# Order of turns, gate and up and down products within an item of the experts' loop, and the place of the gather

## The chip, the cores and the metric

The kernel runs on one core of a Trainium2 chip. The metric is the device time of one execution in microseconds, the lower the better. Engines are named as the profile names them: PE (matrix products, with PEld for its weight loads and PEldq or PEq for its sequencer), DVE (vector), ACT (scalar functions), POOL (general), SP (here only the issuer of transfers).

## What is computed

One layer of a streaming encoder over 512 prompt rows and 64 sample rows of width 1024, in float32: two kinds of attention in parallel, an output projection, and then a mixture of 64 experts of which each row takes six. The change touches the experts alone. Cut to that part:

```python
def moe_ffn(h, p):
    scores = jax.nn.sigmoid((h @ p['w_router']).astype(jnp.float32))
    ...
    _, eidx = lax.top_k(sel, TOP_K)                      # TOP_K = 6 of N_EXPERTS = 64
    wts = jnp.take_along_axis(scores, eidx, axis=-1)
    wts = wts / jnp.sum(wts, axis=-1, keepdims=True) * ROUTED_SCALE
    comb = jnp.sum((eidx[..., None] == jnp.arange(N_EXPERTS)) * wts[..., None], axis=-2)
    g = jnp.einsum('td,edf->tef', h, p['w_gate'])        # 1024 -> 256 per expert
    u = jnp.einsum('td,edf->tef', h, p['w_up'])
    a = jax.nn.silu(g) * u * comb[..., None].astype(h.dtype)
    routed = jnp.einsum('tef,efd->td', a, p['w_down'])   # 256 -> 1024
    shared = (jax.nn.silu(h @ p['w_sg']) * (h @ p['w_su'])) @ p['w_sd']
    return routed + shared
```

## The kernel before

The 576 x 6 pairs of row and expert are sorted by expert into items of 64 slots; an item holds rows of one expert only. The table `START` holds the first item of each expert, and every engine reads its loop bounds from it. In this input the loop has 90 items, one to three per expert. A gathered row of 1024 lies as two halves of 512 in two partitions, so an item's rows fill the 128 partitions of a buffer `HG` (two of them).

For item i the work passes through the engines like this:
- POOL gathers the rows by an indirect DMA into `HG[i % 2]` (`gather`, line 602; its copy of the index column is line 604, its DMA line 607). It scatters finished rows from `YO` in the same way (`scatter`, lines 612 and 615).
- ACT copies `HG` to `HGS` (`stage`, line 1468), and `HG` is free again.
- PE transposes `HGS` into bank 1 (`turn_in`, four transposes, line 1126). DVE copies bank 1 to `HGT` (line 1989), which has one buffer.
- PE forms gate and up from `HGT` into bank 0 (`gate_up`, line 1133, 16 products in the code, 32 records in the trace). The 64 slots are 64 columns of weights, and the two halves of the array work side by side.
- ACT applies SiLU to the gate half (line 1496), DVE multiplies by the up half into `AC` (line 1992).
- PE transposes `AC` into bank 2 (`turn_out`, line 1145), ACT copies it to `AE` (line 1494).
- PE forms the down products from `AE` into bank 3 (`down`, line 1140, 8 records), DVE copies them to `YO` (line 1983), POOL scatters them.

These steps are overlapped by hand over three items. In `item` (line 1147) PE's order is: gate and up of item i, turn-out of item i - 1, turn-in of item i + 1, down of item i - 1. Each step waits on semaphore counts: `hgt_ready`, `ac_ready`, `hg_staged`, `ae_ready`, `yo_ready`. There is no scheduler; the order of the code is the order of the engine.

`experts` (line 1172) is the body of a loop over turns of five experts (`NS = 5` buffers of weights, `GE`, `UE`, `DN`). For each expert PE waits once for its three loads (`exp_ld`, line 1177); further items of the same expert run in an inner loop (line 1181). At the head of a turn two bounds are read into registers (lines 1174, 1175); in the first item of an expert one more is read (line 1152). After four turns the loop ends, 16 records of shared-expert products follow (line 1189), and a second loop goes on. SP refills the weights: down weights of the expert four ahead once the previous expert's down products are done (line 403), gate and up weights of the expert five ahead once gate and up are done (lines 399, 400). An expert's weights are 3 MB.

Of the kernel before, what the change touches and what calls it, by code (L numbers as in the profile page):

```python
# [13 lines left out]
I32 = mybir.dt.int32  # L14
# [11 lines left out]
NT = TP // P + 1  # L26
# [6 lines left out]
TOPK, TOPG = 6, 4  # L33
# [4 lines left out]
ADA_FIRST = 4  # L38
SLOT = 64
NI = NE + T * TOPK // SLOT  # L40
IC = NI + 4
YK = 8
ON_PE = [(2, 1), (2, 1, 0), (2, 1, 0), (3, 2, 1, 0)]
NONE = 1 << 14
# [2 lines left out]
def build(nc, x_prompt, x_sample, cache_a_k, cache_a_v, cache_b_k, cache_b_v, c_prompt, c_sample, w_ada, b_ada,  # L47
# [3 lines left out]
    with ctx:  # L51
# [69 lines left out]
        NS = 5  # L121
# [57 lines left out]
        def rt(*shape, dt=F32):  # L179
            n = 1  # L180
            for s in shape:
                n *= s
            r0[0] += n
            assert r0[0] <= a_tmp
            return at(r0[0] - n, *shape, dt=dt)
# [31 lines left out]
        PLI = rt(NT, 8, dt=I32)  # L217
        COLF = rt(NT, 8)
        PLF = rt(NT, 8)
        RECI = rt(NT, 8, dt=I32)  # L220
        RECF = rt(NT, 8)
        ITEMS = rt(IC)
        PLACES = rt(SLOT)
        oh_base = r0[0]
# [138 lines left out]
        def _(sp):  # L363
# [98 lines left out]
            sp.wait_ge(scattered[0], (pairs + 2) * 16)  # L462
            sp.wait_ge(scattered[1], (pairs + 1) * 16)
            sp.wait_ge(gathered[0], (pairs + 2) * 16)
            sp.wait_ge(gathered[1], (pairs + 1) * 16)
            sp.wait_ge(hg_staged, pairs * 2 + 2)
            for t in range(NT):
                if t == 2:
# [13 lines left out]
        def _(pool):  # L482
# [119 lines left out]
            def gather(i, x, column):  # L602

                pool.tensor_copy(ICUR[:, x:x + 1], column).then_inc(cur_tok, 1)  # L604
                pool.wait_ge(cur_tok, i + 1)
                pool.sem_inc(pool_mark)
                pool.indirect_dma_start(HG[x], None, h2_halves, bass.IndirectOffsetOnAxis(ap=ICUR[:, x:x + 1], axis=0),  # L607
                                        bounds_check=2 * T - 1, oob_is_err=False).then_inc(gathered[x], 16)
# [15 lines left out]
                                        bounds_check=2 * T * YK - 1, oob_is_err=False).then_inc(scattered[x], 16)  # L624
            pool.wait_ge(hg_staged, 1)
            gather(2, 0, IDX[:, 0, 3:4])
            with pool.Fori(0, pairs) as g:
                for x in range(2):
                    i = g * 2 + x
                    pool.wait_ge(hg_staged, i + 2)  # L630
                    pool.sem_inc(pool_mark)
                    gather(i + 3, 1 - x, IDX[:, 0, bass.ds(i + 4, 1)])
                    pool.wait_ge(yo_ready, i + 2)
                    pool.sem_inc(pool_mark)
                    scatter(i, x)
# [1 line left out]
            pool.sem_inc(pool_mark)  # L637
            scatter(pairs * 2, 0)
            pool.wait_ge(gathered[0], (pairs + 2) * 16)
            pool.wait_ge(gathered[1], (pairs + 1) * 16)  # L640
            pool.sem_inc(pool_mark)

            for t in range(NT):
# [8 lines left out]
        def _(pe):  # L652
# [491 lines left out]

                pe.transpose(bank[2][:, 0:P], AC, IDENT).then_inc(at_done, 1)  # L1145

            def item(i, j, before, ahead=None):

                pe.wait_ge(hgt_ready, i + 1)
                pe.wait_ge(ac_ready, i + 1)  # L1150
                gate_up(j)
                after = pe.value_load(START[0:1, bass.ds(ahead, 1)], min_val=1, max_val=NI) if ahead is not None else None
                turn_out()
                pe.wait_ge(hg_staged, i + 2)
                pe.sem_inc(pe_mark)
                turn_in()
                pe.wait_ge(ae_ready, i + 1)
                pe.wait_ge(yo_ready, i + 1)
                pe.sem_inc(pe_mark)
                down(before)  # L1160
                return after
# [10 lines left out]
            def experts(e, count, turns):  # L1172

                lo = pe.value_load(START[0:1, bass.ds(e, 1)], min_val=0, max_val=NI - 1)
                hi = pe.value_load(START[0:1, bass.ds(e + 1, 1)], min_val=1, max_val=NI)
                for j in range(count):
                    pe.wait_ge(exp_ld[j], (turns + 1) * 48)
                    pe.sem_inc(pe_mark)
                    after = item(lo, j, (j + NS - 1) % NS, e + (j + 2) if j < count - 1 else None)
                    with pe.If_lt(pe.to_reg(lo + 1), pe.to_reg(hi)):  # L1180
                        with pe.Fori(lo + 1, hi) as i:
                            item(i, j, j)
                    lo, hi = hi, after
# [58 lines left out]
        def _(act):  # L1242
# [245 lines left out]
            with act.Fori(0, pairs) as g:  # L1488

                act.activation(CT[:, 0, 2:3], CT[:, 0, 3:4], ACT.Silu)  # L1490
                for x in range(2):
                    i = g * 2 + x
                    act.wait_ge(at_done, i + 1)
                    act.copy(AE.rearrange("p f s -> p (f s)"), bank[2][:, 0:P]).then_inc(ae_ready, 1)  # L1494
                    act.wait_ge(gu_done, i + 1)
                    act.activation(SI, bank[0][:, 0:P], ACT.Silu).then_inc(silu_done, 1)
                    act.wait_ge(hgt_done, i + 2)
                    stage(i + 2, x, (g + 2) * 16)

            act.wait_ge(at_done, pairs * 2 + 1)  # L1500
            act.copy(AE.rearrange("p f s -> p (f s)"), bank[2][:, 0:P]).then_inc(ae_ready, 1)
# [30 lines left out]
        def _(dve):  # L1532
# [452 lines left out]
            with dve.Fori(0, pairs) as g:  # L1985
                for x in range(2):
                    i = g * 2 + x
                    dve.wait_ge(hgt_done, i + 2)
                    dve.tensor_copy(hgt, bank[1][:, :]).then_inc(hgt_ready, 1)  # L1989
                    dve.wait_ge(silu_done, i + 1)  # L1990
                    dve.wait_ge(at_done, i + 1)
                    dve.tensor_tensor(AC, SI, bank[0][:, P:2 * P], ALU.mult).then_inc(ac_ready, 1)
                    out_rows(i, x, (g + 1) * 16)
# [76 lines left out]
```

## Time and profile before

| what | value |
|---|---|
| median of three runs | 1108.23 us (1107.69 to 1109.72) |
| profiled execution, span | 1107.3 us |
| PE busy, of the span | 1048.1 us (95%) |
| DVE, ACT, POOL busy | 397.4, 274.7, 296.4 us |
| bytes moved | 304.31 MB, mean 275 GB/s |
| expert stage on PE | from about 483 to 1054 us |

The page gives no time of the profiled execution beside its span; the runs' median stands 0.9 us above that span. A busy PE is not a PE at its peak: the ends of its matmuls are modelled, and two neighbours overlap in the record. So the distances between starts are what is to be read. Line 1133 is gate and up, 1126 turn-in, 1145 turn-out, 1140 down.

### The profile page before, as it was taken

How to read it: one execution, taken by the hardware profiler on the slowest of the kernel's cores; microseconds unless marked ns; L12 is line 12 of the kernel's file. 1: busy time of each engine (PE TensorE's matmuls, PEld its weight loads, DVE VectorE, ACT ScalarE, POOL GpSimd, SP SyncE). 2: the span in 40 equal slices, each digit the busy share in tenths (PEclk: the TensorE clock that was granted, in tenths of full speed). 3: DMA queues.
4: the chain of work that ended last, by engine and by line, in shares of the span. 5: the costliest groups of instructions: out<-in, count | busy, mean ns of one | idle time of the engine just before them, and what ended most of it. 6: DMA issues, size and time to landing. Idle time of an engine off the chain costs nothing.

```text
span 1107.3 us, 19313 instructions
## 1 busy us (share of the span) xinstructions
PE 1048.1 (95%) x6471; PEld 654.0 (59%) x6472; DVE 397.4 (36%) x951; ACT 274.7 (25%) x733; POOL 296.4 (27%) x500
## 2 busy tenths in 40 slices
PE   3999999999998999999999999999999999999994
PEld 1677755556666446766565656656656566666641
DVE  3633310665754227632222222222222222222257
ACT  3200003665754005021112111111111111111132
POOL 1000002003531000424343342333434334333412
PEclk9999999999999999999999999999999999999997
DMA  8822245006860008569989999999999999999982
GB/s 331 298 76 76 77 171 184 2 1 232 287 209 1 0 1 313 193 260 385 346 308 412 415 414 414 415 415 410 406 365 363 385 414 413 415 393 413 364 323 94
DMA packets 80436, 304.31 MB, mean 275 GB/s; under 512 B 13398, under 2 KB 15512, under 8 KB 62984
## 3 DMA queue, kind: packets, MB, share of 16 engines
q1 hardware_dynamic: 63480, 268.26, 62.1%
q0 software_dynamic: 16256, 33.08, 8.0%
q10 hardware_dynamic: 656, 2.36, 0.5%
q8 instruction: 30, 0.49, 0.2%
q14 instruction: 14, 0.11, 0.0%
HBM read 290.26 MB, written 33.82 MB: 293 GB/s over the span
## 4 chain that ended last, share of the span: by engine, by line
PE 59%; DMA 2%; DVE 2%; issue 1%; POOL 1%; ACT 1%; SPq 1%; ACTq 0%; POOLq 0%; DVEq 0%
PE bank L1133 27%; PE bank L1140 15%; PE bank L1055 5%; PE bank L1126 3%; DMA arena<-in_w_down 2%; PE bank L1145 2%; PE bank L1189 1%; PE bank L741 1%; PE bank L742 1%; PE bank L1220 1%; POOL arena L592 1%; PE bank L1061 1%; PE bank L1114 0%; DVE arena L2000 0%; DVE arena L2020 0%
## 5 line engine op out<-in xcount | busy, mean ns | idle before, releaser
L1133 PE MATMUL bank<-arena 128*64 128x256 f32 x2880 | 330.7, 381 | 12.6 <-issue 11.1
L1133 PEld LDWEIGHTS bank<-arena 128*64 128x64 f32 x2880 | 247.8, 137 | 118.0 <-issue 62.8
L1989 DVE COPY arena<-bank 128x512 f32<-128x512 f32 x90 | 62.2, 692 | 330.0 <-PE bank L1126 330.0
L1140 PE MATMUL bank<-arena 128*64 128x512 f32 x728 | 176.3, 601 | 1.5 <-DVE arena L1983 0.6
L1494 ACT COPY arena<-bank 128x128 f32<-128x128 f32 x90 | 23.9, 266 | 405.9 <-PE bank L1145 405.9
L607 POOL DMA_INDIRECT arena<-h_rows,arena x93 | 98.2, 1056 | 82.6 <-POOL arena L604 78.0
L615 POOL DMA_INDIRECT y_rows<-arena x91 | 93.2, 1024 | 86.2 <-POOL arena L612 79.7
L790 PE MATMUL bank<-arena 128*128 128x288 f32 x448 | 108.9, 406 | 0.3 <-DVE arena L1636 0.3
L1983 DVE COPY arena<-bank 128x512 f32<-128x512 f32 x91 | 62.9, 692 | 102.1 <-PE bank L1140 102.1
L790 PEld LDWEIGHTS bank<-arena 128*128 128x128 f32 x448 | 85.0, 190 | 24.5 <-issue 1.1
L1140 PEld LDWEIGHTS bank<-arena 128*64 128x64 f32 x728 | 52.1, 136 | 67.2 <-issue 66.4
L1468 ACT COPY arena<-arena 128x512 f32<-128x512 f32 x92 | 56.9, 618 | 83.9 <-DMA arena<-h_rows,arena 82.8
L612 POOL COPY arena<-arena 128x1 uint32 x91 | 16.5, 182 | 189.7 <-DVE arena L1983 189.7
L829 PE MATMUL bank<-arena 128*128 128x512 f32 x128 | 61.4, 611 | 0.9 <-issue 0.6
L1055 PE MATMUL bank<-arena 128*128 128x512 f32 x128 | 55.1, 592 | 0.0
L1126 PE MATMUL bank<-arena 128*128 128x128 f32 x364 | 54.6, 273 | 0.0
L517 POOL DMA_DIRECT2D out<-arena x10 | 5.7, 576 | 158.4 <-ACT arena L1292 158.4
L1671 DVE SCALAR_TENSOR_TENSOR arena<-bank,arena 128x288 f32<-128x288 f32 x48 | 21.2, 456 | 60.8 <-PE bank L790 60.5
L1126 PEld LDWEIGHTS bank<-arena 128*128 128x128 f32 x364 | 42.8, 141 | 0.1
L1055 PEld LDWEIGHTS bank<-arena 128*128 128x128 f32 x128 | 24.2, 190 | 30.1 <-issue 30.1
L1712 DVE CUSTOM_DVE_ANT_0 arena<-arena,bank 128x128 f32<-128x128 f32 (+4 forms) x40 | 17.9, 483 | 59.9 <-PE bank L883 55.7
L829 PEld LDWEIGHTS bank<-arena 128*128 128x128 f32 x128 | 22.3, 189 | 27.8 <-issue 25.3
(297 smaller groups left out, 1085.7 us busy)
## 6 DMA issues: line engine op xcount, KB each, us to landing
arena<-in_w_gate SPq DMA_DIRECT2D x64, 1024.0 KB, 12.9
arena<-in_w_up SPq DMA_DIRECT2D x64, 1024.0 KB, 16.5
arena<-in_w_down SPq DMA_DIRECT2D x64, 1024.0 KB, 16.1
arena<-in_w_ada SPq DMA_DIRECT2D x8, 2048.0 KB, 11.1
arena<-in_w_in SPq DMA_DIRECT2D x5, 2048.0 KB, 8.0
arena<-in_w_ada SPq DMA_DIRECT2D x8, 1024.0 KB, 18.0
arena<-y_rows SPq DMA_DIRECT2D x4, 2048.0 KB, 14.1
arena<-in_w_out SPq DMA_DIRECT2D x2, 2048.0 KB, 9.9
```

The costliest lines, as they stand in the source:

```text
L607: pool.indirect_dma_start(HG[x], None, h2_halves, bass.IndirectOffsetOnAxis(ap=ICUR[:, x:x + 1], axis=0), bounds_check=2 * T - 1, oob_is_e ...
L615: pool.indirect_dma_start(y_halves, bass.IndirectOffsetOnAxis(ap=ICUR[:, 2 + x:3 + x], axis=0), YO[x], None, bounds_check=2 * T * YK - 1, ...
L790: last = pe.matmul(bank[out][:, 0:TH], left[:, k, c * P:c * P + P], right[:, k, :], start=(first and k == 0), stop=(k == 3), skip_group_ch ...
L829: last = pe.matmul(out[:, :], HT[:, k, t * P:t * P + P], w[:, k, :], start=(k == 0), stop=(k == KC - 1))
L1055: last = pe.matmul(bank[WOB[t][n]][:, :], OT[:, k, t * P:t * P + P], w[n][:, k, :], start=(k == 0), stop=(k == KC - 1))
L1126: last = pe.transpose(bank[1][:, c * P:c * P + P], HGS[:, c * P:c * P + P], IDENT)
L1133: last = pe.matmul(bank[0][n * SLOT:n * SLOT + SLOT, 0:2 * P].rearrange("p (g f) -> p g f", f=P), HGT[:, k % 4, k // 4, :], w[:, :, n * P: ...
L1140: last = pe.matmul(bank[3][n * SLOT:n * SLOT + SLOT, :], AE[:, f, :], DN[j][:, f, 512 * n:512 * n + 512], start=(f == 0), stop=(f == 1))
L1468: act.copy(HGS, HG[x]).then_inc(hg_staged, 1)
L1494: act.copy(AE.rearrange("p f s -> p (f s)"), bank[2][:, 0:P]).then_inc(ae_ready, 1)
L1983: dve.tensor_copy(YO[x], bank[3][:, :]).then_inc(yo_ready, 1)
L1989: dve.tensor_copy(hgt, bank[1][:, :]).then_inc(hgt_ready, 1)
```

## The change

Three things change together.

1. On PE, `item` does all turns first: turn-in of item i + 1, turn-out of item i - 1, then the wait for the expert's weights, gate and up of item i, down of item i - 1.
2. ACT stages the next rows ahead of SiLU, as the turn-in now comes ahead of gate and up. DVE's copy into `HGT` waits in addition for `gu_done`, since `HGT` has one buffer and gate and up of the item before still read it.
3. POOL gathers item i + 4 ahead of the scatter in its loop, instead of i + 3, with one more gather ahead of the loop. The index table grows by one column, and two routing tables shrink from eight to six columns.

```diff
-IC = NI + 4
+IC = NI + 5
...
             gather(2, 0, IDX[:, 0, 3:4])
+            pool.wait_ge(hg_staged, 2)
+            gather(3, 1, IDX[:, 0, 4:5])
             with pool.Fori(0, pairs) as g:
                 for x in range(2):
                     i = g * 2 + x
-                    pool.wait_ge(hg_staged, i + 2)
+                    pool.wait_ge(hg_staged, i + 3)
                     pool.sem_inc(pool_mark)
-                    gather(i + 3, 1 - x, IDX[:, 0, bass.ds(i + 4, 1)])
+                    gather(i + 4, x, IDX[:, 0, bass.ds(i + 5, 1)])
...
-            def item(i, j, before, ahead=None):
+            def item(i, j, before, ahead=None, loaded=None):
 
                 pe.wait_ge(hgt_ready, i + 1)
-                pe.wait_ge(ac_ready, i + 1)
-                gate_up(j)
-                after = pe.value_load(START[0:1, bass.ds(ahead, 1)], min_val=1, max_val=NI) if ahead is not None else None
-                turn_out()
                 pe.wait_ge(hg_staged, i + 2)
                 pe.sem_inc(pe_mark)
                 turn_in()
+                pe.wait_ge(ac_ready, i + 1)
+                turn_out()
+                if loaded is not None:
+                    pe.wait_ge(*loaded)
+                    pe.sem_inc(pe_mark)
+                gate_up(j)
+                after = pe.value_load(START[0:1, bass.ds(ahead, 1)], min_val=1, max_val=NI) if ahead is not None else None
                 pe.wait_ge(ae_ready, i + 1)
...
                 for j in range(count):
-                    pe.wait_ge(exp_ld[j], (turns + 1) * 48)
-                    pe.sem_inc(pe_mark)
-                    after = item(lo, j, (j + NS - 1) % NS, e + (j + 2) if j < count - 1 else None)
+                    after = item(lo, j, (j + NS - 1) % NS, e + (j + 2) if j < count - 1 else None, (exp_ld[j], (turns + 1) * 48))
...
-                    act.wait_ge(gu_done, i + 1)
-                    act.activation(SI, bank[0][:, 0:P], ACT.Silu).then_inc(silu_done, 1)
                     act.wait_ge(hgt_done, i + 2)
                     stage(i + 2, x, (g + 2) * 16)
+                    act.wait_ge(gu_done, i + 1)
+                    act.activation(SI, bank[0][:, 0:P], ACT.Silu).then_inc(silu_done, 1)
...
                     dve.wait_ge(hgt_done, i + 2)
+                    dve.wait_ge(gu_done, i + 1)
                     dve.tensor_copy(hgt, bank[1][:, :]).then_inc(hgt_ready, 1)
```

On PE, the inner loop over further items of an expert, before:

```order
L1133 MATMUL bank<-arena 64x256 [waits ac_ready,hgt_ready]
L1133 MATMUL bank<-arena 64x256 x15
L1145 MATMUL bank<-arena 128x128
L1154 REGISTER_ALU
L1126 MATMUL bank<-arena 128x128 [waits hg_staged]
L1126 MATMUL bank<-arena 128x128 x3
L1140 MATMUL bank<-arena 64x512 [waits ae_ready,yo_ready]
L1140 MATMUL bank<-arena 64x512 x3
L1181 REGISTER_ALU
```

The same loop on PE in the changed kernel, where line 1128 is turn-in, 1147 turn-out, 1135 gate and up, 1142 down:

```order
L1152 REGISTER_ALU [waits hgt_ready]
L1128 MATMUL bank<-arena 128x128 [waits hg_staged]
L1128 MATMUL bank<-arena 128x128 x3
L1147 MATMUL bank<-arena 128x128 [waits ac_ready]
L1135 MATMUL bank<-arena 64x256 x16
L1142 MATMUL bank<-arena 64x512 [waits ae_ready,yo_ready]
L1142 MATMUL bank<-arena 64x512 x3
L1184 REGISTER_ALU
```

Gate and up now stands between the turns and down; the wait for `hgt_ready` comes first, the wait for `ae_ready` behind gate and up.

On ACT, one of the two items of its loop, before (1494 copies `AE`, 1496 is SiLU, 1468 stages):

```order
L1494 COPY arena<-bank 128x128 [waits at_done]
L1496 ACTIVATE arena<-bank 128x128 [waits gu_done]
L1497 REGISTER_ALU
L1467 ISA [waits hgt_done]
L1468 COPY arena<-arena 128x512 [waits gathered0]
```

And on ACT in the changed kernel (1497 copies `AE`, 1471 stages, 1501 is SiLU):

```order
L1497 COPY arena<-bank 128x128 [waits at_done]
L1498 REGISTER_ALU
L1470 ISA [waits hgt_done]
L1471 COPY arena<-arena 128x512 [waits gathered0]
L1501 ACTIVATE arena<-bank 128x128 [waits gu_done]
```

The staging, with its wait for the gather, moved ahead of SiLU.

## Rows read from the trace of the kernel before

**Rows 1.** Page, chain that ended last: share of the span by engine.
```profile
PE 59%; DMA 2%; DVE 2%; issue 1%; POOL 1%; ACT 1%; SPq 1%; ACTq 0%; POOLq 0%; DVEq 0%
```

**Rows 2.** Windows: us, busy us (x instructions) per engine, PEclk, DMA share, GB/s.
```profile
480.00:1056.00 576.00, 561.89 (x4079) 351.17 (x4080) 144.12 (x275) 101.40 (x318) 220.31 (x359) 1.00 0.99 391
```

**Rows 3.** Timeline of one item: start us, us, engine, line, operation, [idle before].
```profile
801.79 0.14 PEld L1145 LDWEIGHTS bank<-arena 128*128 128x128 f32 x1 [0.39 <-issue]
...
801.85 0.47 PEld L1126 LDWEIGHTS bank<-arena 128*128 128x128 f32 x4
...
802.17 0.27 ACT L1494 COPY arena<-bank 128x128 f32<-128x128 f32 x1 [4.88 <-PE bank L1145]
...
802.54 0.23 PEld L1140 LDWEIGHTS bank<-arena 128*64 128x64 f32 x4 [0.22 <-issue]
802.58 1.94 PE L1140 MATMUL bank<-arena 128*64 128x512 f32 x8
802.60 0.69 DVE L1989 COPY arena<-bank 128x512 f32<-128x512 f32 x1 [3.37 <-PE bank L1126]
...
804.31 3.65 PE L1133 MATMUL bank<-arena 128*64 128x256 f32 x32
...
804.55 0.69 DVE L1983 COPY arena<-bank 128x512 f32<-128x512 f32 x1 [1.06 <-PE bank L1140]
...
807.89 0.14 PEld L1145 LDWEIGHTS bank<-arena 128*128 128x128 f32 x1 [0.39 <-issue]
```

**Rows 4.** Timeline of the weight loads in the attention stage, 128-wide, then 64-wide.
```profile
232.31 0.97 PEld L912 LDWEIGHTS bank<-arena 128*128 128x128 f32 x8
233.41 0.20 PEld L885 LDWEIGHTS bank<-arena 64*64 64x64 f32 x4
```

**Rows 5.** Timeline at the last item: down products, then a turn.
```profile
1052.45 1.94 PE L1140 MATMUL bank<-arena 128*64 128x512 f32 x8
...
1054.32 0.14 PEld L1145 LDWEIGHTS bank<-arena 128*128 128x128 f32 x1 [0.81 <-issue]
```

**Rows 6.** Timeline across a turn of the loop over five experts.
```profile
808.68 1.94 PE L1140 MATMUL bank<-arena 128*64 128x512 f32 x8
...
811.36 3.67 PE L1133 MATMUL bank<-arena 128*64 128x256 f32 x32 [0.75 <-issue]
```

**Rows 7.** Lines 1155, 1159, 1174 on PE's sequencer, 805 to 812 us: ns, start us.
```profile
L1155 PEldq EVENT_SEMAPHORE  x1: 51/51/51, 805.7 to 805.7; - x1
...
L1159 PEldq EVENT_SEMAPHORE  x1: 51/51/51, 808.6 to 808.6; - x1
...
L1174 PEldq TENSOR_LOAD <-arena x1: 303/303/303, 809.4 to 809.4; - x1
```

**Rows 8.** Waits: engine, line, waited for: us in total, times, longest us.
```profile
PE bank L1133 <- issue: 11.1, 12, 2.1
```

**Rows 9.** Timeline: a gather and the staging of its rows.
```profile
695.16 1.05 POOL L607 DMA_INDIRECT arena<-h_rows,arena  x1 [0.86 <-POOL arena L604]
...
703.09 0.62 ACT L1468 COPY arena<-arena 128x512 f32<-128x512 f32 x1 [1.86 <-DMA arena<-h_rows,arena]
```

**Rows 10.** Windows, columns as in rows 2, of four stretches of the expert stage.
```profile
530.00:580.00 50.00, 49.17 (x365) 31.02 (x363) 12.62 (x24) 8.90 (x28) 19.92 (x33) 1.00 0.89 320
580.00:736.00 156.00, 151.59 (x1074) 92.56 (x1070) 37.85 (x72) 26.74 (x84) 58.73 (x96) 1.00 1.02 414
...
780.00:900.00 120.00, 117.19 (x867) 73.79 (x865) 30.66 (x58) 21.14 (x66) 46.92 (x77) 1.00 0.97 383
900.00:980.00 80.00, 79.07 (x585) 49.94 (x583) 20.19 (x39) 14.55 (x46) 31.79 (x51) 1.00 1.02 413
```

**Rows 11.** Timeline of PE near 736 us; line 403, one issue, to landing.
```profile
736.22 3.67 PE L1133 MATMUL bank<-arena 128*64 128x256 f32 x32 [1.52 <-DMA arena<-in_w_down]
...
L403 SPq DMA_DIRECT2D arena<-in_w_down x1: 1167/1167/1167, 710.7 to 710.7; - x1
...
DMA to landing us min/median/max: 25.1/25.1/25.1
```

## What is predicted, and why

> **What bounds the kernel now.** I read three views in this order: the chain of work that ended last, a table of one long stretch, and the timeline of single items. The chain lies 59% on PE [rows 1]. In the expert stage, 480 to 1056 us, PE is busy 561.9 of 576 us at a granted clock of 1.00, and no other compute engine exceeds 221 us [rows 2]. The timeline shows a bead on a string: one turn-out is followed by the next 6.10 us later (801.79, 807.89), and nearly every item looks the same to 0.01 us [rows 3]. There are 90 items in the loop (2,880 gate and up matmuls at 32 each). So PE's own order is what counts, with two exceptions that the prediction needs: a seam at every turn of the loop over five experts, and one long stretch in which DMA is as full as it gets.
>
> **One item, cut into its pieces.** From [rows 3]: the first turn's weight load (801.79) to the first down matmul (802.58) is 0.79 us; down to the next gate and up 1.73 (802.58 to 804.31); gate and up to the next turn 3.58 (804.31 to 807.89). Sum 6.10. The turns' own weight loads end at 802.32 (801.85 + 0.47). The down products' first weight load comes only at 802.54, 0.10 us after ACT ended AE (802.17 + 0.27 = 802.44). So PE waits about 0.2 us in each item for a copy that was started by the turn just made.
>
> **Edit 1: turns, then gate and up, then down.** AE is now made while gate and up runs (3.4 us), so down products no longer wait for it. Gate and up, which now follows the turns, needs neither of their results. What is late next is the array itself, which changes between 128-wide and 64-wide weights; I price the three joints anew:
> - turns to gate and up. Where nothing was waited for, 64-wide loads followed 128-wide ones after 233.41 - (232.31 + 0.97) = 0.13 us [rows 4], against 0.22 here. Gain 0.09; with no gap at all it would be 0.22, with the hole kept 0. I take 0.12, close to the row, so 0.79 becomes 0.67.
> - gate and up to down, 64-wide to 64-wide. Down to gate is such a joint: 1.73 us for four pairs of 512 columns, i.e. 0.427 each and 0.02 over. Gate and up is eight pairs of the same length: 3.44.
> - down to turns, 64-wide to 128-wide. The last item shows this joint: 1052.45 to 1054.32, 1.87 us [rows 5].
> New item: 0.67 + 3.44 + 1.87 = 5.98 us, 0.12 less; between 0 and 0.22. The narrow-to-wide joint costs 0.14 wherever it stands; it merely moves. Over 90 items: 10.8 us (0 to 19.8).
>
> The Trainium skill, TensorEngine Tiling (Array Packing), Key Properties, says that a change of tiling mode drains TensorE. The 0.14 of the narrow-to-wide joint agrees. Taken strictly for the other joint as well, the hole after the turns would stay and the first term would be 0; that is rival A.
>
> **Edit 2, not named as one: the seam.** At a turn of the loop PE has a hole: down at 808.68, gate and up only at 811.36, 2.68 instead of 1.73, so 0.95 us lost [rows 6]. No load is waited for: PE's sequencer passes the mark before down at 808.6, then works through branch, loop counter and two register loads (the first at 809.4), and gate and up goes out at 811.3 [rows 6, 7]. It can't start earlier because it stood at the wait for AE until 808.6. In the same item it had issued gate and up, whose matmuls began at 804.31, by 805.7 [rows 3, 7], so it runs about 19 of 32 matmuls ahead when nothing stops it. In the new order nothing stops it between gate and up and down. Counted from the start of gate and up, it has issued down by 1.4 us, or by 2.3 if it can never be more than 19 matmuls ahead; plus 2.7 for the seam's chain that is 4.1 to 5.0, before down ends at 3.44 + 1.87 = 5.31. The hole closes. There are twelve idle times before L1133 put down to issue, 11.1 us [rows 8]; one, the longest at 2.1, is the start of the stage. The other eleven make 9.0 us, and with the 0.2 by which the modelled end of down (1.94) exceeds its slot (1.73) that is 11.2 us; gate to gate I read 11.1. (The twelfth seam, near 659, is covered by shared-expert matmuls.)
>
> The Trainium skill, Advanced Engine Details and Errata, Engine Queue Depths, gives TensorE's queue as 64 deep. Down's 16 entries behind the 38 left of gate and up would fit, which speaks for the 1.4; the result is the same by either.
>
> **What is added.** (a) HGT has one buffer, so DVE's copy now waits for gate and up to end, and the next turn-in waits for that copy. The copy takes 0.69; DVE's copy of down's result begins 0.24 after the slot of down ends (804.55 to 804.31), and a release reaches PE 0.10 after the copy [rows 3]: 1.03 us, with one or two tenths for PE's waits 1.2, beside 1.87 us of down. Cover 0.7; nothing shows. AC's product stands behind the copy on DVE and is wanted half a microsecond later still, by the turn-out behind the four turn-ins. (b) ACT stages the next rows ahead of SiLU, so a late gather would delay SiLU. POOL issues gathers at the same place of its cycle as now, behind a scatter, but for an item one further on. From the gather's start at about 4.7 us into an item until SiLU would be held up there are 12.0 - 4.7 + 3.7 = 11 us. In the densest stretch a gather started at 695.16 and its staging at 703.09: 7.9 us [rows 9]. Cover 3. (c) The expert's wait now stands ahead of gate and up and behind the turns, so 0.67 us of turns is done during any wait for weights. SP's queue keeps its order and its conditions. One more column of indices and one more gather ahead of the loop: under 0.1 us each, beside other work.
>
> **What DMA allows.** The sum so far is 10.8 + 11.1 = 21.9 us. But from 580 to 736 us DMA moves 414 GB/s at a share of 1.02, where it moves 320 just before and 383 from 780 to 900 [rows 10]: a ceiling. At its end PE waits, 1.52 us idle, for weights issued at 710.7 that land 25.1 us later at 735.8; gate and up begins at 736.22 [rows 11]. That moment is fixed by the stream of loads, which can only be earlier by what PE gained before DMA was full, since SP refills a buffer when PE has left it. Until 580 that is 16 items and one seam: 16 x 0.12 + 0.95 = 2.9 us. The 39 items ahead of 736 gain 4.7 + 4.4 (four seams) on PE and would still arrive 6.2 too early. From 736.2 to the end of the stage there are 51 items and seven seams, 6.1 + 6.7 = 12.8 us; from 780 to 900 DMA has slack and follows PE. Total 2.9 + 12.8 = 15.7 us. The tail behind 1056 us only shifts.
>
> Span 1107.3 - 15.7 = 1091.6. The median of the three runs is 0.9 us above the span of the profiled execution, so 1092.5 us.
>
> **Rivals.**
> A. The hole after the turns stays. For it: every joint between widths that I can see costs something. Against: its length equals the release by ACT. Then 0.95 + 6.7 = 7.7 us of gain: 1100.5.
> B. The seam stays, because the sequencer meets the wait for HGT first and something behind it is slow. Then 1.9 + 6.1 = 8.0: 1100.2. Against: the wait for HGT stands behind the register work, not ahead of it.
> C. 414 GB/s is not a ceiling, and an earlier request is served earlier: then nearly all 21.9 us, 1086.3. Against: 414 and, from 900 to 980, 413 GB/s, and not more [rows 10].
> D. Slower: the chain from the end of gate and up through DVE's copy to the next turn is longer than down. Place: the first turn of each item. It costs 0.1 us x 90 = 9 us for every tenth that it exceeds 1.87 + 0.12; with the seams gained (11.1) it ends above the old time from 2.1 us on. At 2.2 us the item is 6.31: 1108.2 + 19 - 11 = 1116. Against: 1.0 to 1.2 us by rows.
> E. PE's gains are given back at a wait for loads in the last third as well, or the order has no effect: 1108.
>
> **How the numbers follow.** Forecast 0.50 (about 1089 to 1096, with a joint of 0.09 to 0.15 and a little given back late), A 0.17, B 0.12, C 0.10, D 0.07, E 0.04. The range reaches from C to A and B: 1086 to 1101, leaving out D, E. Faster by over 0.2% (what a measurement of this kernel can tell from no change): 0.50 + 0.17 + 0.12 + 0.10 = 0.89; within 0.2%: 0.04; slower 0.07.
>
> **What would show it.** Turn to turn 5.98 us in a regular item, with gate and up to down 3.44 and down to turns 1.87; the idle time before down gone; items at a loop turn as long as the others; DVE's copy into HGT ending some 0.7 us ahead of the turn; SiLU not behind a staging that waits for a gather; one or more waits for weights near 640 to 735 of together about 6 us more than now. Wrong would be: an item over 6.05 us, a turn-in released by DVE, or a hole of 0.9 us left at the loop's turn.

## The result, and the profile after

| | before | changed |
|---|---|---|
| median | 1109.72 us (1107.69 to 1111.63, 5 runs beside the changed kernel) | 1102.85 us (1102.58 to 1104.47, 5 runs) |
| span of the profiled execution | 1107.3 us | 1101.1 us |
| ratio | 1 | 0.9944 (95% interval 0.9931 to 0.9957) |

The change gains 6 to 7 us. The prediction was 1092.5 us with a range of 1086 to 1101: the sign was right, but the gain was forecast at more than twice its size, and the measured time lies above the range.

The first page view of the changed kernel, the chain that ended last, stands against [rows 1]. DMA now has 7% of it where it had 2%. The second line is from the page's costliest groups; line 1135 is gate and up.

```profile
PE 54%; DMA 7%; DVE 2%; SPq 1%; POOL 1%; ACT 1%; issue 1%; ACTq 0%; POOLq 0%; DVEq 0%
...
L1135 PE MATMUL bank<-arena 128*64 128x256 f32 x2880 | 334.0, 385 | 11.7 <-DMA arena<-in_w_down 11.7
```

All of PE's idle time ahead of gate and up is now for weights: 11.7 us in six waits. The idle time "issue" of [rows 8], 11.1 us ahead of gate and up, is gone from the loop; what is left of it in this stage is one time of 2.0 us ahead of the first turn-in.

The timeline of the changed kernel over one item, across the same turn of the loop as [rows 6] (columns as in [rows 3]; 1128 is turn-in, 1147 turn-out, 1142 down, 1993 DVE's copy into `HGT`, 1497 ACT's copy of `AE`, 1471 its staging, 1501 SiLU):

```profile
801.48 0.42 PEld L1128 LDWEIGHTS bank<-arena 128*128 128x128 f32 x4 [0.81 <-issue]
...
802.18 3.22 PEld L1135 LDWEIGHTS bank<-arena 128*64 128x64 f32 x32 [0.17 <-issue]
802.18 3.67 PE L1135 MATMUL bank<-arena 128*64 128x256 f32 x32
802.29 0.27 ACT L1497 COPY arena<-bank 128x128 f32<-128x128 f32 x1 [1.90 <-PE bank L1147]
802.45 0.62 ACT L1471 COPY arena<-arena 128x512 f32<-128x512 f32 x1
...
805.68 1.89 PE L1142 MATMUL bank<-arena 128*64 128x512 f32 x8
...
805.90 0.28 ACT L1501 ACTIVATE arena<-bank 128x128 f32<-128x128 f32 x1 [2.83 <-PE bank L1135]
805.90 0.69 DVE L1993 COPY arena<-bank 128x512 f32<-128x512 f32 x1 [3.61 <-PE bank L1135]
...
807.50 0.42 PEld L1128 LDWEIGHTS bank<-arena 128*128 128x128 f32 x4 [0.81 <-issue]
...
808.20 3.67 PE L1135 MATMUL bank<-arena 128*64 128x256 f32 x32
```

Start to start: turns to gate and up 0.70 us (801.48 to 802.18), gate and up to down 3.50 (to 805.68), down to the next turn 1.82 (to 807.50). Sum 6.02 where it was 6.10. The gate and up of 808.20 is the one that stood at 811.36 in [rows 6], and its item is no longer than the others.

PE's sequencer at this turn of the loop, lines 1164 (the mark ahead of down, behind all of gate and up), 1184 (end of an inner loop, behind down), 1200 (the turn) and 1179 (the first register load of the new turn), columns as in [rows 7]:

```profile
L1164 PEldq EVENT_SEMAPHORE  x1: 51/51/51, 803.5 to 803.5; - x1
...
L1184 PEldq ALU_OP  x1: 32/32/32, 804.4 to 804.4; - x1
...
L1200 PEldq COMPARE_BRANCH  x1: 219/219/219, 804.7 to 804.7; - x1
...
L1179 PEldq TENSOR_LOAD <-arena x1: 300/300/300, 805.1 to 805.1; - x1
```

The register load runs 0.6 us before down begins (805.68); before, it ran 0.7 us after (809.4 against 808.68, [rows 6, 7]). All of down is issued by 804.4, that is 2.2 us after gate and up began. The prediction had 1.4 us, or 2.3 if the sequencer is never more than 19 matmuls ahead, and the trace shows the second: at 0.109 us for a matmul of gate and up (3.50 / 32) some 20 matmuls are issued and not yet done at 803.5, and again some 20 at 804.4, an estimate from these starts. The Trainium skill, Advanced Engine Details and Errata, Engine Queue Depths, gives TensorE's queue as 64 deep. This trace shows a lead of some 20 matmuls with their 20 weight loads, about 40 entries; the 1.4 us for which that depth was called to speak did not come. The seam closes by either.

The windows of the changed kernel, columns as in [rows 2]:

```profile
530.00:580.00 50.00, 50.00 (x372) 27.03 (x368) 13.51 (x26) 9.80 (x30) 20.73 (x33) 1.00 0.92 338
580.00:736.00 156.00, 148.22 (x1072) 82.83 (x1072) 36.98 (x70) 27.45 (x82) 59.02 (x96) 1.00 1.02 415
734.00:740.00 6.00, 5.72 (x36) 4.17 (x38) 0.26 (x1) 0.30 (x2) 1.05 (x1) 0.72 1.02 413
780.00:900.00 120.00, 120.00 (x900) 65.98 (x898) 31.54 (x60) 23.33 (x70) 48.81 (x81) 1.00 1.00 390
900.00:980.00 80.00, 80.00 (x605) 44.22 (x601) 20.50 (x39) 15.04 (x45) 33.12 (x54) 1.00 1.02 414
980.00:1036.00 56.00, 52.08 (x374) 29.19 (x369) 13.51 (x26) 9.78 (x30) 20.73 (x33) 0.97 1.01 404
```

Compare [rows 10]. From 530 to 580 DMA follows the faster PE, 338 GB/s for 320. From 580 to 736 it stands at 415 for 414, and PE is less busy than before, 148.2 for 151.6 us. From 900 on it is at 414 again, and from 980 PE idles.

Where it idles, in the timeline of the changed kernel: five of the six items whose gate and up waited for weights (the sixth, at 635.68, waited 0.59 us), and the item behind the last of them:

```profile
644.62 3.67 PE L1135 MATMUL bank<-arena 128*64 128x256 f32 x32 [2.85 <-DMA arena<-in_w_down]
...
725.09 3.67 PE L1135 MATMUL bank<-arena 128*64 128x256 f32 x32 [1.24 <-DMA arena<-in_w_down]
...
734.28 5.36 PE L1135 MATMUL bank<-arena 128*64 128x256 f32 x32 [3.10 <-DMA arena<-in_w_down]
...
1020.88 3.67 PE L1135 MATMUL bank<-arena 128*64 128x256 f32 x32 [1.91 <-DMA arena<-in_w_down]
...
1028.97 5.36 PE L1135 MATMUL bank<-arena 128*64 128x256 f32 x32 [2.00 <-DMA arena<-in_w_down]
1036.68 3.67 PE L1135 MATMUL bank<-arena 128*64 128x256 f32 x32
```

Two of the waits are followed by a gate and up of 5.36 us in place of 3.67; from 734 to 740 us the granted clock is 0.72, between the two levels of 1.2 and 2.4 GHz, after PE had stood idle for 3.10 us.

From one start of gate and up to the next I read 6.02 us in every item but eight (and the one with the shared-expert products). The eight exceed it by 15.5 us together; before, such excess other than the seams was 1.7. So the 6.2 us of span are made up thus, from the starts of gate and up:

| term | us |
|---|---|
| 89 distances, 0.08 each | +7.1 |
| eleven seams gone | +11.1 |
| shared-expert item 0.3; first item 1.7 shorter, but begun 1.3 later | +0.7 |
| waits for weights and low clock behind them, 15.5 - 1.7 | -13.8 |
| sum (5.4 read at the last gate and up, 1048.09 to 1042.70; another 0.8 comes behind it) | +5.1 |

PE gained 18 to 19 us; waits for weights, and the low clock behind some of them, took 14 of them back. That is a reading of two traces; the runs below try it.

### The profile page after: what moved, and what is told of

Same layout as the page of the kernel before. It is cut to its first block, busy times and chain, and to the rows that moved or that the text cites. A ratio compares the mean times of both kernels' runs of the same rounds, so it can differ in the third digit from the quotient of the medians.

```text
span 1101.1 us, 19316 instructions
## 1 busy us (share of the span) xinstructions
PE 1040.9 (95%) x6471; PEld 609.5 (55%) x6472; DVE 397.4 (36%) x951; ACT 279.4 (25%) x733; POOL 297.8 (27%) x502
## 4 chain that ended last, share of the span: by engine, by line
PE 54%; DMA 7%; DVE 2%; SPq 1%; POOL 1%; ACT 1%; issue 1%; ACTq 0%; POOLq 0%; DVEq 0%
PE bank L1135 26%; PE bank L1142 12%; DMA arena<-in_w_down 7%; PE bank L1057 5%; PE bank L1128 4%; PE bank L1192 1%; PE bank L743 1%; PE bank L744 1%; PE bank L1223 1%; POOL arena L592 1%; PE bank L1147 1%; SPq L400 1%; PE bank L1063 1%; DVE arena L2004 0%; DVE arena L2024 0%
## 5 line engine op out<-in xcount | busy, mean ns | idle before, releaser
L1135 PE MATMUL bank<-arena 128*64 128x256 f32 x2880 | 334.0, 385 | 11.7 <-DMA arena<-in_w_down 11.7
L1135 PEld LDWEIGHTS bank<-arena 128*64 128x64 f32 x2880 | 203.4, 138 | 117.0 <-issue 27.1
L1142 PE MATMUL bank<-arena 128*64 128x512 f32 x728 | 171.9, 592 | 0.6 <-DVE arena L1986 0.6
L792 PEld LDWEIGHTS bank<-arena 128*128 128x128 f32 x448 | 85.0, 190 | 24.5 <-issue 1.1
L1501 ACT ACTIVATE arena<-bank 128x128 f32<-128x128 f32 x90 | 25.0, 278 | 269.7 <-PE bank L1135 269.7
L1142 PEld LDWEIGHTS bank<-arena 128*64 128x64 f32 x728 | 53.0, 137 | 65.0 <-issue 51.6
L1128 PEld LDWEIGHTS bank<-arena 128*128 128x128 f32 x364 | 38.4, 142 | 74.2 <-issue 74.1
L612 POOL COPY arena<-arena 128x1 uint32 x91 | 16.5, 182 | 174.5 <-DVE arena L1986 174.5
L1128 PE MATMUL bank<-arena 128*128 128x128 f32 x364 | 59.9, 287 | 2.0 <-issue 2.0
L1471 ACT COPY arena<-arena 128x512 f32<-128x512 f32 x92 | 57.2, 622 | 16.8 <-DMA arena<-h_rows,arena 16.5
L1057 PEld LDWEIGHTS bank<-arena 128*128 128x128 f32 x128 | 24.8, 194 | 31.3 <-issue 31.3
## 6 DMA issues: line engine op xcount, KB each, us to landing
arena<-y_rows SPq DMA_DIRECT2D x4, 2048.0 KB, 18.2
```

The costliest lines, as they stand in the source:

```text
L792: last = pe.matmul(bank[out][:, 0:TH], left[:, k, c * P:c * P + P], right[:, k, :], start=(first and k == 0), stop=(k == 3), skip_group_ch ...
L1057: last = pe.matmul(bank[WOB[t][n]][:, :], OT[:, k, t * P:t * P + P], w[n][:, k, :], start=(k == 0), stop=(k == KC - 1))
L1128: last = pe.transpose(bank[1][:, c * P:c * P + P], HGS[:, c * P:c * P + P], IDENT)
L1135: last = pe.matmul(bank[0][n * SLOT:n * SLOT + SLOT, 0:2 * P].rearrange("p (g f) -> p g f", f=P), HGT[:, k % 4, k // 4, :], w[:, :, n * P: ...
L1142: last = pe.matmul(bank[3][n * SLOT:n * SLOT + SLOT, :], AE[:, f, :], DN[j][:, f, 512 * n:512 * n + 512], start=(f == 0), stop=(f == 1))
L1471: act.copy(HGS, HG[x]).then_inc(hg_staged, 1)
```

## The experiments

The theory (T): the order gives about 19 us on PE, the stream of expert weights gives most of it back. Rivals: the waits have another cause (the gathers moved ahead, or the one wait per expert for three loads), or the new order made the items slower than it seems and the loads only show it.

**1 and 2. Both kernels with a lighter stream of weights.** Each refill brings half of up and half of down, 2 MB for 3. The other halves of the buffers keep old weights, so the outputs differ from the reference; the products run over the whole buffers as before.

```diff
-                sp.dma_start(UE[j], w_up[...]).then_inc(exp_ld[j], 16)
+                sp.dma_start(UE[j][:, 0:some, :], w_up[...][:, 0:some, :]).then_inc(exp_ld[j], 16)
...
-                sp.dma_start(DN[j], w_down[...]).then_inc(exp_ld[j], 16)
+                sp.dma_start(DN[j][:, 0:some, :], w_down[...][:, 0:some, :]).then_inc(exp_ld[j], 16)
...
-                    load_down(e + (NS - 1), (j + NS - 1) % NS)
+                    load_down(e + (NS - 1), (j + NS - 1) % NS, 1)
...
-                load_wide(e + NS, j)
+                load_wide(e + NS, j, KC // 2)
```

> The kernel before, with every refill of weights cut from 3 MB to 2 MB per expert (half of the up weights and half of the down weights stay stale, so the products are of mixed weights; PE's work is unchanged). Theory (the changed kernel is held back by the stream of weight loads): here PE alone binds, so little changes: the one wait for weights near 736 us goes, 1.7 us, about 1108 us; items 6.10 us, eleven seams of about 0.95 us stay. Rival (waits come from something else than the volume): the same 1108 to 1110, it does not tell alone, it is the partner of the next run.

> The changed kernel with the same cut of each refill from 3 MB to 2 MB per expert (stale halves of up and down weights, PE's work unchanged). Theory (load stream): the eight waits and slow-clock items that together cost 15.5 us go, items 6.02 us throughout, about 1087.5 us, i.e. 1.8 to 2.0% under the light kernel before. Rival (the waits are for issue order, gathers or staging, not for volume): waits of 5 us or more stay, 1095 to 1103 us.

Measured: before with light loads 1107.55 us (1105.30 to 1108.86), ratio to the kernel before 0.9985 (0.9974 to 0.9997); changed with light loads 1088.64 (1087.12 to 1089.72), ratio 0.9814 (0.9797 to 0.9830). In the trace of the second every item takes 6.02 us, but for one of 6.18 and the one with the shared-expert products, and no gate and up waits for weights. Its window of the dense stretch:

```profile
580.00:736.00 156.00, 155.87 (x1135) 85.44 (x1135) 38.55 (x73) 28.64 (x86) 60.39 (x99) 1.00 0.89 330
```

So without the ceiling the change is worth 18.9 us (1107.55 - 1088.64), against 7.1 + 11.1 = 18.2 in the table above, and the volume of the loads costs the changed kernel 14.2 us (1102.85 - 1088.64) where it cost the old one about 2. Loads bind the new order, hardly the old.

**3. The new order with the sequencer stopped ahead of down**, light loads. This gives back what I took for the seam's cause and leaves the order.

```diff
                 gate_up(j)
...
+                pe.wait_ge(gu_done, i + 1)
                 pe.wait_ge(ae_ready, i + 1)
```

> As the light changed kernel, but PE waits for its own gate and up to be finished before it issues down, so that its sequencer can't run ahead. Theory (the seam closed because nothing stops the sequencer between gate and up and down): each item gains a drain of 0.3 to 0.4 us, and beyond that the loop turns of five experts show a seam again, 0.8 to 1.2 us longer than their neighbours; together 35 to 45 us more than the light changed kernel. Rival (the seam closed because the wait for the expert's weights now stands behind the turns): the drain shows, but loop turns stay as long as other items.

Measured: 1129.85 us (1128.99 to 1130.95), ratio 1.0181 (1.0164 to 1.0198). Timeline across a turn of the loop (the first two rows are a regular item, the last two the turn):

```profile
814.70 1.94 PE L1142 MATMUL bank<-arena 128*64 128x512 f32 x8 [0.16 <-PE bank L1135]
...
816.57 0.66 PE L1128 MATMUL bank<-arena 128*128 128x128 f32 x4
...
821.10 1.94 PE L1142 MATMUL bank<-arena 128*64 128x512 f32 x8 [0.16 <-PE bank L1135]
...
823.62 0.63 PE L1128 MATMUL bank<-arena 128*128 128x128 f32 x4 [0.59 <-issue]
```

Down to turn is 1.87 us in the regular item and 2.52 at the loop's turn: a hole of 0.65, put down to issue. It is there because the sequencer waits at down and gone when it does not. The size falls short of the 0.8 to 1.2 expected: most of the eleven seams are 0.6 to 0.7, together 7.2 us. The wait for the expert's weights stands behind the turns here too, so its new place is not what closed the seam. The stop itself costs every item 0.38 us (6.40 for 6.02). The two together, 34 + 7 us, are the 41.2 by which the run is longer.

**4. Turn-out alone ahead of gate and up**, the rest as before, light loads.

```diff
                 pe.wait_ge(ac_ready, i + 1)
+                turn_out()
                 gate_up(j)
...
-                turn_out()
```

> The light kernel before with one part alone: turn-out stands ahead of gate and up, turn-in stays behind it. AE is then ready in time and nothing stops the sequencer, but there are two blocks of wide weights in each item instead of one. Theory (each change of width costs: 0.17 us wide to narrow, 0.14 narrow to wide): item 6.10 - 0.05 + 0.31 = 6.36 us, seams gone, about 12 us slower than the light kernel before. Rival (only the wait for AE cost something, joints are free): item about 5.9 to 6.0 us, 10 to 25 us faster than the light kernel before.

Measured: 1115.19 us (1114.14 to 1116.73), ratio 1.0056 (1.0039 to 1.0073), 7.6 us more than experiment 1. All seams are gone, which is 11 us, but an item takes 6.32 (expected were 6.36, and 12 us more for the whole). Its timeline (1145 is turn-out, 1133 gate and up, 1126 turn-in, 1140 down):

```profile
800.27 0.14 PEld L1145 LDWEIGHTS bank<-arena 128*128 128x128 f32 x1 [0.81 <-issue]
800.53 3.67 PE L1133 MATMUL bank<-arena 128*64 128x256 f32 x32
...
804.13 0.42 PEld L1126 LDWEIGHTS bank<-arena 128*128 128x128 f32 x4 [0.39 <-issue]
...
804.72 0.20 PEld L1140 LDWEIGHTS bank<-arena 128*64 128x64 f32 x4 [0.17 <-issue]
...
806.59 0.14 PEld L1145 LDWEIGHTS bank<-arena 128*128 128x128 f32 x1 [0.81 <-issue]
```

0.26 + 3.60 + 0.59 + 1.87 = 6.32 us. Down's first weights are loaded 0.17 us behind the last turn's (804.72), though `AE` was made long before; with the wait for `AE` it was 0.22 [rows 3]. So that wait was worth 0.05 us of the hole, not 0.2. There are two changes from wide to narrow weights here and two back; the changed kernel has one of each. So one pair more costs 0.30 us an item, 27 us over 90. The Trainium skill, TensorEngine Tiling (Array Packing), Key Properties, says that a change of tiling mode drains TensorE. The 0.30 agrees in sign. In the changed kernel what such a change costs can be read as 0.17 us behind the turns and 0.07 behind down (1.82 for 1.75, half of gate and up's 3.50).

**5 and 6. The expert's wait split in two.** Gate and up waits for its own weights only (a count of 32 where it was 48), down for down's.

```diff
             def load_down(e, j):
-                sp.dma_start(DN[j], w_down[...]).then_inc(exp_ld[j], 16)
+                sp.dma_start(DN[j], w_down[...]).then_inc(down_ld[j], 16)
...
                 pe.wait_ge(yo_ready, i + 1)
                 pe.sem_inc(pe_mark)
+                if down_loaded is not None:
+                    pe.wait_ge(*down_loaded)
+                    pe.sem_inc(pe_mark)
                 down(before)
```

> The changed kernel with the expert's wait split: gate and up wait for the gate and up weights alone, down products for the down weights alone (which land last and are needed one item later). Nothing is left out. Theory (PE waits for the last load to land, the down weights, at eight places, 15.5 us with two items at the lower clock): each wait can shrink by at least the 2.5 us that 1 MB takes at 415 GB/s, so most go, but the stream of loads itself stays the bound and takes most of it back; 3 to 5 us under the changed kernel, 1098 to 1100 us. Rival (gate and up weights land as late as the down weights matter): 1102 to 1104 us as the changed kernel.

> The same split of the expert's wait in the kernel before. Nothing is left out. Theory: there is one wait for weights, 1.7 us near 736 us, and PE binds after it, so 0 to 2 us under the kernel before, 1107 to 1109 us. Rival (the split is worth the same in either order): 3 to 5 us under the kernel before, 1105 us.

Measured: changed and split 1099.10 us (1098.26 to 1101.68), ratio 0.9919 (0.9903 to 0.9935). Before and split 1124.73 (1123.62 to 1126.28), ratio 1.0149 (1.0130 to 1.0167), which no theory had. In the first the waits are shorter and are now for the load that comes next to last:

```profile
722.84 3.67 PE L1137 MATMUL bank<-arena 128*64 128x256 f32 x32 [2.36 <-DMA arena<-in_w_up]
...
731.95 5.36 PE L1137 MATMUL bank<-arena 128*64 128x256 f32 x32 [3.03 <-DMA arena<-in_w_up]
```

So the one wait for three loads costs some 3 us by the medians (the intervals of the ratios, 0.9903 to 0.9935 and 0.9931 to 0.9957, overlap). In the trace the excess over 6.02 us, without the first item, is 11.0 us, for 15.5 and 12.3 in two executions of the changed kernel. Most of the 14 are the volume. In the second the trace shows what the old order does with one more wait on PE's sequencer (1506 copies `AE`, 1142 is down there):

```profile
802.20 0.27 ACT L1506 COPY arena<-bank 128x128 f32<-128x128 f32 x1 [3.83 <-PE bank L1147]
...
802.82 0.23 PEld L1142 LDWEIGHTS bank<-arena 128*64 128x64 f32 x4 [0.46 <-issue]
802.85 1.94 PE L1142 MATMUL bank<-arena 128*64 128x512 f32 x8 [0.25 <-issue]
```

Down's weights are loaded 0.35 us after the copy's end (802.47), not 0.10 as in [rows 3], so items take 6.24 to 6.45 us, and the seams of some 1 us are still there. The same instructions cost nothing in the new order, 6.02 us. They stand behind a wait at which the old order's sequencer really stops, and in the new order are worked off ahead of time: the same cause as the seam's, met by accident.

**7. The changed kernel with half of down's weights**, 2.5 MB an expert, one sixth less; the other half of the buffer keeps old weights.

> The changed kernel with each refill cut from 3 MB to 2.5 MB per expert (half of the down weights stay stale, PE's work unchanged). Theory (volume of the stream): with gathers and scatters the demand falls by about a seventh, under what DMA moved at its ceiling, so all waits go: 1088 to 1090 us, as with 2 MB. Rival (waits scale with the volume): about half of the 14 us comes back, 1095 us.

Measured: 1088.35 us (1086.97 to 1089.46), ratio 0.9812 (0.9794 to 0.9830), as with a third less. The window of the dense stretch:

```profile
580.00:736.00 156.00, 156.00 (x1131) 84.97 (x1129) 39.43 (x75) 29.32 (x88) 60.71 (x99) 1.00 0.99 393
```

393 GB/s suffice for a PE that never waits, at a share of 0.99. With the whole volume DMA gives 415 and PE is busy 148.2 of the same 156 us. So a sixth less is enough to leave PE as the bound.

**8. The changed kernel with the gather where it was**, item i + 3 (the loop's three lines and the extra gather of part 3 undone).

```diff
-                    pool.wait_ge(hg_staged, i + 3)
+                    pool.wait_ge(hg_staged, i + 2)
                     pool.sem_inc(pool_mark)
-                    gather(i + 4, x, IDX[:, 0, bass.ds(i + 5, 1)])
+                    gather(i + 3, 1 - x, IDX[:, 0, bass.ds(i + 4, 1)])
```

> The changed kernel with its gather part undone: the loop gathers item i + 3 ahead of the scatter, as before, PE's, ACT's and DVE's order as changed. Theory (a gather takes 6.4 to 7.9 us from its start to the staging, and here the staging wants it 2.4 us after its start and SiLU 5.7 us after): items become 0.3 to 0.8 us longer, and ACT's staging waits for the gather in nearly every item; 1130 to 1170 us. Rival (the gather's place has room to spare as PE is the bound): 1101 to 1104 us.

Measured: 1108.21 us (1106.26 to 1112.65), ratio 1.0002 (0.9989 to 1.0015): between the two expectations, and in neither. ACT now waits for gathered rows at nearly every staging (waits: engine, line, waited for: us, times, longest), and in 20 items PE's turn-in with it:

```profile
ACT arena L1469 <- DMA arena<-h_rows,arena: 349.8, 86, 16.5
...
PE bank L1126 <- ACT arena L1469: 12.3, 20, 1.7
```

```profile
607.01 1.06 POOL L607 DMA_INDIRECT arena<-h_rows,arena  x1 [0.85 <-POOL arena L604]
...
613.88 0.62 ACT L1469 COPY arena<-arena 128x512 f32<-128x512 f32 x1 [4.08 <-DMA arena<-h_rows,arena]
614.75 0.66 PE L1126 MATMUL bank<-arena 128*128 128x128 f32 x4
```

Gather to staging is 6.9 us here, longer than an item. 55 items still take 6.02 us; most of the others take 6.04 to 7.8, 14 us more together, and only one gate and up still waits for weights (3.0 us, and 1.7 for the low clock behind it, where the changed kernel lost 15.5). So the late gathers cost more than the total shows: they slow PE, and a slower PE waits less for weights. The part of the change on POOL, which the prediction costed at nothing, carries 5 to 6 us of the gain: with the turns first, rows are wanted earlier, and the old gather is too late for it.

**9, 10 and 11, together. The changed kernel again; the split one with SP asking for gate and up ahead of down; the gather's part alone in the kernel before.**

```diff
             def refill(e, j, down):
 
+                first = sp.value_load(START[0:1, bass.ds(e + 1, 1)], ...)
+                sp.wait_ge(gu_done, first)
+                load_wide(e + NS, j)
                 if down:
...
-                first = sp.value_load(START[0:1, bass.ds(e + 1, 1)], ...)
-                sp.wait_ge(gu_done, first)
-                load_wide(e + NS, j)
```

> The changed kernel, unaltered, beside the next two on one chip, so that they can be compared: 1101 to 1104 us, ratio 0.993 to 0.996.

> The split wait, and in SP's queue the gate and up weights of the expert five ahead now stand ahead of the down weights of the expert four ahead, which are needed after them. Nothing is left out. Theory (gate and up wait for the stream; in it 1 MB of down weights now stands ahead of what they need): gate and up weights land up to another 2.5 us earlier where DMA is full, 1096 to 1098 us, 2 us under the split alone. Rival (down products wait for their weights instead, and after an expert of two or three items the down weights are asked for later): 1099 to 1103 us.

> The gather part of the change alone: the kernel before, with the gather of item i + 4 ahead of the scatter and one gather more ahead of the loop. PE's order is as before. Theory (in the old order PE never waited for a gather): no difference, 1107 to 1110 us, ratio 0.998 to 1.002, though ACT's waits for gathers shrink. Rival (early gathers help by themselves): 3 us or more faster.

Measured: the changed kernel 1101.88 us (1099.39 to 1104.06), ratio 0.9937 (0.9922 to 0.9952); split and swapped 1098.97 (1098.51 to 1100.99), ratio 0.9918 (0.9905 to 0.9931); the gather alone 1110.39 (1108.73 to 1111.77), ratio 1.0011 (1.0002 to 1.0020). The order of SP's requests does nothing beyond the split. As the rival of that run had it, down products wait for their weights instead, 4.2 us in five waits, the longest 1.8 at 739.77; and behind that stop of the sequencer, at a turn of the loop, the hole put down to issue is back, 0.59 us. The gather's part gains nothing on its own and is worth 5 to 6 us in the new order: the two parts must be read together. The best kernel found is the split one (0.9919, or 0.9918 with the swap), some 3 us below the changed one by medians; beside the changed kernel of the same series the intervals overlap (from 0.9922 and up to 0.9931), so that difference is not shown.

The second execution of the changed kernel has its waits for weights elsewhere. Gate and up waits 3.66 us at 646.74, 1.63 at 923.14, and 1.77 and 1.97 in the last experts. All excess over 6.02 us, without the first item and the shared-expert one, is 12.3 us there, for 15.5 in the first; behind the 40th gate and up it is 5.6, for 7.4. What is taken back varies by some us from one execution to the next, and its place too.

## Why the prediction was wrong

- **The item.** 6.02 us, not 5.98. Turns to gate and up 0.70 for 0.67, gate and up to down 3.50 for 3.44, down to turn 1.82 for 1.87. A gain of 0.08 for 0.12, so the term was 3.7 us too large over the stage. Its reason was in part wrong. PE was said to wait about 0.2 us for `AE`; but with nothing to wait for the hole behind the turns is still 0.17 us, for 0.22 before and 0.13 forecast (here and in experiment 4). Most of the hole stayed, as rival A had it. The item of 6.10 us that A made of it did not come, since turns to gate and up shrank by 0.09: 0.05 from the hole, and 0.04 because gate and up's first matmul starts with its first weight load, where down's started 0.04 behind. Experiment 4 shows that what is late is the change of weight widths. The 3.44 was worked out from down's slots, 0.43 for 512 columns, and gate and up takes 3.50.
- **The seam.** 11.1 us forecast, 11.1 read. Rival B fell. Experiment 3 shows the cause, and experiments 4 and 6 agree with it: register work costs when it stands behind a wait at which the sequencer really stops.
- **What is added.** Right for the changed kernel. DVE's copy into `HGT` ends at 806.59 and the turn starts at 807.50: cover 0.9 us for the 0.7 forecast, rival D fell. SiLU is not held up by a gather: ACT waited for gathered rows only twice, and 16.4 of those 16.5 us are one wait at the stage's start. But the step took the gather's part as harmless and free, and did not see that the new order needs it (experiment 8).
- **What DMA allows, up to 736 us.** Right in kind. The gate and up of 736.22 [rows 11] came at 734.28, 1.9 us earlier where 2.9 were forecast: 16 items at 0.08 and a seam of 0.95 are 2.2. Waits of about 6 us more near 640 to 735 were forecast; I read 9.7 (0.65 + 2.92 + 1.32 + 3.17 + 1.68) for 1.7 before, so 8 more, of which 1.7 is the low clock.
- **What DMA allows, behind 736 us. This is the step that failed.** "51 items and seven seams, 6.1 + 6.7 = 12.8 us" took PE as the bound to the end. Measured are 3.4 us of it: 4.1 from the items, 6.7 from the seams, less 1.7 for the item at low clock behind the wait at 734 and 5.7 in the last experts (1.98 + 2.07 + 1.69). From the 66th gate and up (899.06 before) to the 90th the changed kernel even takes 1.2 us more, 150.2 for 149.0. With lighter loads none of this is lost (experiments 2 and 7), so it is the stream. The row that spoke against it was there: 413 GB/s at a share of 1.02 from 900 to 980 us [rows 10], the very numbers by which the stretch to 736 was called a ceiling. I named them only against rival C, and gave "gains given back in the last third as well" 0.04. With the same reasoning there, only what PE gains from 736 to 900 us counts, 26 items and four seams, 3.1 + 4.2 = 7.3 us; with the 2.9 ahead of it that gives 1107.3 - 10.2 + 0.9 = 1098.0 us. That is nearer, and still 4.9 below what was measured; the low clock, which had no term, is 3.4 of these.
- **The low clock behind a wait** had no term. In two places a wait for weights was followed by a gate and up 1.69 us longer (5.36 for 3.67), 3.4 us in all. The trace of the kernel before had the same step at the stage's start, 2.12 us idle and then 5.36 us for the first gate and up at a granted clock of 0.72 (483 to 489 us).

Between the forecast's 15.7 us and the 6.2 of span lie 9.5: the step behind 736 us missed 9.4, the term up to it 1.0, and 0.8 came in behind the last gate and up, where nothing was forecast (6.2 of span, 5.4 at that gate). Not settled: why the granted clock fell after some waits and not others (2.85 us idle at 644.62 cost nothing, 2.00 at 1028.97 did, a wait of 1.91 just ahead of it; in the second execution 1.97 behind 1.77 at the same place cost nothing, and in the split kernel 2.04 alone did), and which part of the last waits comes from the lateness of the earlier experts' loads.

## What to carry to other kernels

Price a faster engine against the stream that feeds it in every stretch, by share and GB/s, not only where it already waits: a stretch that is full without a wait is the next bound. PE's sequencer ran ahead here until a wait really stopped it, so look for the last such wait of a loop's body and put long work behind it: with down alone behind the stop (1.8 us) the loop and register work left a hole at the loop's turn, with gate and up and down behind it (5.3 us) none. When work is moved forward, ask of each input whether it arrives earlier too; a prefetch that is worth nothing alone (experiment 11) can be what the new order stands on (experiment 8).

## What the runs showed that I had not expected

- The sequencer's lead was some 20 matmuls with their weight loads in both orders, and that set when down was issued, 2.2 us after gate and up began.
- PE is held up by a sequencer stop even where data is there: waiting for gate and up's own end before down costs 0.38 us an item (experiment 3), and one more pair of changes between 128-wide and 64-wide weights 0.30 us (experiment 4).
- One sixth less volume removes all waits (experiment 7), as one third less does: the 14 us of waits are there at 415 GB/s and gone at 393.
- Short waits can cost more than their length: 3.10 us idle, then 5.36 us for work of 3.67, at a granted clock of 0.72. The longest wait of the second execution, 3.66 us, was followed by 6.32 us for the same work, at 0.50 (646 to 650 us), which is the level of 1.2 GHz.
- Late gathers cost PE 14 us, and the total rose by 5 to 6 only, as the waits for weights shrank in exchange (experiment 8).
